# Rotary embedding in a latent-attention stage: half-swap by a TensorE product in place of a VectorE shuffle, and key products of one head each in place of head pairs

**Profiler page.** How to read it: one execution, slowest core, us unless ns; L and a number is a source line. 1 busy time by engine, 2 the same in 40 slices (tenths; PEclk the granted TensorE clock), 3 DMA queues, 4 the chain that set the end, 5 groups by cost and what they waited for, 6 DMA issues and landing times.

```text
span 2289.7 us, 31728 instructions
## 1 busy us (share of the span) xinstructions
PE 2091.5 (91%) x13668; PEld 1457.0 (64%) x13668; DVE 794.9 (35%) x1632; ACT 427.9 (19%) x892; POOL 38.2 (2%) x34
## 2 busy tenths in 40 slices
PE   6999896887989999999899899999898889999998
PEld 4554665677744444444475688887677678648844
DVE  3494468556321111111245345415563320001001
ACT  2200234221311111111134300003412110000001
POOL 1000200000000000000000000000000000000000
PEclk9999876698989999999999999999997889999999
DMA  9610002303569999999656269753200077899696
GB/s 329 228 37 1 1 1 107 117 2 120 210 266 428 426 425 427 427 426 426 274 222 243 68 256 349 285 189 133 75 1 1 1 276 249 312 412 351 256 344 246
DMA packets 161861, 511.87 MB, mean 224 GB/s; under 512 B 9023, under 2 KB 32270, under 8 KB 149070
## 3 DMA queue, kind: packets, MB, share of 16 engines
q1 hardware_dynamic: 146352, 480.46, 53.7%
q10 hardware_dynamic: 15389, 29.67, 3.4%
HBM read 509.06 MB, written 1.05 MB: 223 GB/s over the span
## 4 chain that ended last, share of the span: by engine, by line
PE 83%; DVE 7%; DMA 4%; ACT 4%; issue 2%; SPq 0%; POOL 0%; ACTq 0%; DVEq 0%; POOLq 0%
PE PS L387 34%; PE PS L2405 10%; PE PS L2426 5%; PE PS L2559 4%; PE PS L2320 4%; PE PS L2331 3%; PE PS L2244 3%; DMA work<-in_moe_w_gate_up_dram 2%; PE PS L2510 2%; PE PS L856 1%; PE PS L628 1%; DMA hT<-in_w_ada_dram 1%; PE PS L848 1%; PE PS L636 1%; PE PS L1667 1%
## 5 line engine op out<-in xcount | busy, mean ns | idle before, releaser
L387 PE MATMUL PS<-hT,work 128*128 128x256 f32 x1456 | 334.1, 391 | 4.5 <-ACT hT L918 4.0
L387 PEld LDWEIGHTS PS<-hT,work 128*128 128x128 f32 x1456 | 282.5, 196 | 51.6 <-issue 10.1
L387 PE MATMUL PS<-work 128*128 128x256 f32 (+3 forms) x896 | 267.0, 459 | 2.4 <-DVE work L1975 1.5
L387 PEld LDWEIGHTS PS<-work 128*128 128x128 f32 (+2 forms) x896 | 168.9, 189 | 98.0 <-issue 75.1
L2405 PE MATMUL PS<-work,sq 128*64 128x512 f32 x1024 | 222.6, 593 | 1.3 <-ACT sq L2349 1.3
L387 PE MATMUL PS<-sq,work 128*128 128x128 f32 x1408 | 162.2, 280 | 11.8 <-DMA work<-in_moe_w_gate_up_dram 11.8
L387 PEld LDWEIGHTS PS<-sq,work 128*128 128x128 f32 x1408 | 161.8, 196 | 13.8 <-DMA work<-in_moe_w_gate_up_dram 12.9
L2405 PEld LDWEIGHTS PS<-work,sq 128*64 128x64 f32 x1024 | 76.0, 137 | 144.5 <-issue 144.5
L2426 PE MATMUL PS<-work 128*64 128x512 f32 x512 | 113.4, 595 | 12.1 <-ACT work L2443 12.1
L2559 PE MATMUL PS<-work 128*64 128x512 f32 (+1 forms) x352 | 114.4, 593 | 2.0 <-ACT work L2589 2.0
L2387 DVE COPY work<-PS 128x1024 f32<-128x1024 f32 x22 | 26.9, 1224 | 232.5 <-PE PS L2426 119.2
(11 more groups left out here) (593 smaller groups left out, 2313.9 us busy)
## 6 DMA issues: line engine op xcount, KB each, us to landing
work<-in_ex_gate_dram SPq DMA_DIRECT2D x32, 2048.0 KB, 12.3
work<-in_ex_up_dram SPq DMA_DIRECT2D x32, 2048.0 KB, 15.3
work<-in_ex_down_dram SPq DMA_DIRECT2D x32, 2048.0 KB, 11.1
work<-in_moe_w_gate_up_dram SPq DMA_DIRECT2D x32, 2048.0 KB, 10.4
work<-in_moe_w_down_dram SPq DMA_DIRECT2D x16, 2048.0 KB, 13.2
work<-in_ada_w_dram ACTq DMA_DIRECT2D x14, 2048.0 KB, 11.6
work<-in_moe_w_gate_up_dram SPq DMA_DIRECT2D x16, 1536.0 KB, 13.0
work<-in_ada_w_dram SPq DMA_DIRECT2D x10, 2048.0 KB, 11.6
```

What stands on the lines that cost most here:

```text
L387: ins = pe.matmul(outp, lhs, rhs, start=n == 0, stop=n == len(pairs) - 1, **kw)
```

**Old kernel.**

- Median of 3 runs: 2288.57 us (2282.69 to 2291.45)
- Profiled execution, its own time: 2291.45 us
- Profiled execution, span: 2289.7 us
- TensorE (PE) busy: 2091.5 us, 91% of the span
- VectorE (DVE) busy: 794.9 us, 35%
- ScalarE (ACT) busy: 427.9 us, 19%
- Chain that ended last: PE 83%, DVE 7%, DMA 4%, ACT 4%
- Mean granted TensorE clock: 0.938 of full speed

**Computes.**

```python
def apply_rope(x, pos):                      # x: [..., 32]
    half = QK_ROPE // 2
    inv_freq = ROPE_THETA ** (-jnp.arange(half, dtype=jnp.float32) / half)
    ang = pos.astype(jnp.float32)[:, :, None, None] * inv_freq
    cos, sin = jnp.cos(ang), jnp.sin(ang)
    x1, x2 = xf[..., :half], xf[..., half:]
    out = jnp.concatenate([x1 * cos - x2 * sin, x2 * cos + x1 * sin], axis=-1)

def mla_mixer(h, pos, w_in, q_norm, w_qb, kv_norm, w_kvb, w_out):
    proj = h @ w_in
    q_lat, kv_lat, k_rope = jnp.split(proj, [Q_LORA, Q_LORA + KV_LORA], axis=-1)
    q = (rms_norm(q_lat, q_norm) @ w_qb).reshape(B, S, H, QK_NOPE + QK_ROPE)
    q_rope = apply_rope(q[..., QK_NOPE:], pos)
    kv = (rms_norm(kv_lat, kv_norm) @ w_kvb).reshape(B, S, H, QK_NOPE + V_HEAD)
    k_nope, v = kv[..., :QK_NOPE], kv[..., QK_NOPE:]
    k_rope = apply_rope(k_rope[:, :, None, :], pos)[:, :, 0, :]
    # causal softmax attention over q = (q_nope, q_rope), k = (k_nope, k_rope); then @ w_out
```

**Modification.** The shuffle is replaced by products with a constant 32x32 signed permutation (`rot`), one for the key (an eighth "mla" tile) and one for each query head (16 new "rot" tiles, issued after the queries and before the keys). VectorE multiplies each of these PSUM tiles by the sine table as it empties it, then multiplies the rotary rows of all 16 queries by the cosine in one operation and adds in two. The sine table loses its sign. The key products go one head to a tile, always to partitions 0 to 63, so there are 16 key tiles where there were eight. The wait on `rope` within the scores falls away, since the sums for all queries now come behind one signal that TensorE awaits before the first scores (the same wait for a count of 2, which now also counts the angles' signal and the last sum).

```diff
+    rot = np.zeros((QK, QK))
     half = ROPE // 2
-    turn = np.zeros((P, 1))
-    turn[64:64 + half] = -1
-    turn[64 + half:64 + ROPE] = 1
-    put("turn_sign", turn)
+    for i in range(half):
+        rot[64 + half + i, 64 + i] = -1
+        rot[64 + i, 64 + half + i] = 1
+    put("rot", rot)
...
-                       ("bonus", ["dve"] * 4), ("w_out", ["dve"] * 8), ("mla", ["act"] * 7),
-                       ("q", ["act"] * 16), ("kv", ["act"] * 12), ("mla_out", ["dve"] * 8),
+                       ("bonus", ["dve"] * 4), ("w_out", ["dve"] * 8), ("mla", ["act"] * 7 + ["dve"]),
+                       ("q", ["act"] * 16), ("rot", ["dve"] * 16), ("kv", ["act"] * 20), ("mla_out", ["dve"] * 8),
...
         u = U["mla_q"]
+        rot = const("rot")[RP, RP]
+        o = tile_begin("mla", 7)
+        pe.wait_ge(S["emptied_act"], tile_owner[first_tile["mla"] + 6][1])
+        product(o[RP, 0:N], [(rot, kr[RP, :])]).then_inc(S["tile_full"], 1)
         for h in range(HM):
...
+        for h in range(HM):
+            o = tile_begin("rot", h)
+            pe.wait_ge(S["emptied_act"], tile_owner[first_tile["q"] + h][1])
+            product(o[RP, 0:N], [(rot, qh[RP, h, :])]).then_inc(S["tile_full"], 1)
         arrived(u + 2)
         normed(pe, 7)
         w = unit(u + 2, 2, 2048)
-        for g in range(HP):
-            o = tile_begin("kv", g)
-            for k in range(2):
-                for m in range(2):
-                    h = 2 * g + m
-                    ins = pe.matmul(o[half(m), 0:N], w[:, k, h * P:h * P + 64], kvn[:, k, :], start=k == 0, stop=k == 1)
-            ins.then_inc(S["tile_full"], 1)
+        for h in range(HM):
+            product(tile_begin("kv", h)[0:64, 0:N], [(w[:, k, h * P:h * P + 64], kvn[:, k, :]) for k in range(2)])\
+                .then_inc(S["tile_full"], 1)
...
-        if g == HP // 2:
-            pe.wait_ge(S["rope"], 3)
...
-                act.activation(sinF[RP, :], ang[RP, :], ACT.Sin, scale=const("turn_sign")[RP, :]).then_inc(S["rope_tables"], 1)
+                act.activation(sinF[RP, :], ang[RP, :], ACT.Sin).then_inc(S["rope_tables"], 1)
...
-        for g in range(HP):
-            o = tile_full(act, "kv", g)
-            act.activation(kf[0:64, 2 * g, :], o[0:64, 0:N], ACT.Copy)
-            evac("kv", g, kf[0:64, 2 * g + 1, :], o[64:P, 0:N])
+        for h in range(HM):
+            evac("kv", h, kf[0:64, h, :], tile_full(act, "kv", h)[0:64, 0:N])
...
+        o = tile_full(dve, "mla", 7)
         dve.wait_ge(S["emptied_act"], tile_owner[first_tile["mla"] + 6][1])
-        swapped = [(i + ROPE // 2) % ROPE for i in range(ROPE)]
-        dv.link(dve.stream_shuffle(tmp[RP, 1, :], kr[RP, :], swapped))
         dv.link(dve.tensor_tensor(tmp[RP, 0, :], kr[RP, :], cosF[RP, :], ALU.mult))
-        dv.link(dve.tensor_tensor(tmp[RP, 1, :], tmp[RP, 1, :], sinF[RP, :], ALU.mult))
-        dve.tensor_tensor(kf[RP, :, :], over(tmp[RP, 0, :], HM), over(tmp[RP, 1, :], HM), ALU.add)
-
-        for j, turned in enumerate((xc, sq)):
-            dve.wait_ge(S["emptied_act"], tile_owner[first_tile["q"] + 8 * j + 7][1])
-            q8, t8 = qh[RP, 8 * j:8 * j + 8, :], turned[RP, :, :]
-            dv.link(dve.stream_shuffle(t8, q8, swapped))
-            dve.tensor_tensor(q8, q8, over(cosF[RP, :], HM // 2), ALU.mult)
-            dv.link(dve.tensor_tensor(t8, t8, over(sinF[RP, :], HM // 2), ALU.mult))
-            dve.tensor_tensor(q8, q8, t8, ALU.add).then_inc(S["rope"], 1)
+        dve.tensor_tensor(tmp[RP, 1, :], o[RP, 0:N], sinF[RP, :], ALU.mult).then_inc(S["emptied_dve"], 1)
+        dve.wait_ge(S["emptied_dve"], tile_owner[first_tile["mla"] + 7][1])
+        dv.link(dve.tensor_tensor(kf[RP, :, :], over(tmp[RP, 0, :], HM), over(tmp[RP, 1, :], HM), ALU.add))
+
+        turned = [xc, sq]
+        for h in range(HM):
+            o = tile_full(dve, "rot", h)
+            dve.tensor_tensor(turned[h // 8][RP, h % 8, :], o[RP, 0:N], sinF[RP, :], ALU.mult).then_inc(S["emptied_dve"], 1)
+        dve.wait_ge(S["emptied_dve"], tile_owner[first_tile["rot"] + HM - 1][1])
+        dve.wait_ge(S["emptied_act"], tile_owner[first_tile["q"] + HM - 1][1])
+        dv.link(dve.tensor_tensor(qh[RP, :, :], qh[RP, :, :], over(cosF[RP, :], HM), ALU.mult))
+        for j in range(2):
+            q8 = qh[RP, 8 * j:8 * j + 8, :]
+            ins = dve.tensor_tensor(q8, q8, turned[j][RP, :, :], ALU.add)
+            if j == 0:
+                dv.link(ins)
+        ins.then_inc(S["rope"], 1)
```

More of the change, by code:

```diff
@@ L351, in build @@
     unit_tile["mla"] = [("mla", 3), ("mla", 6)]
-    unit_tile["mla_q"] = [("q", 7), ("q", 15), ("kv", 11)]
+    unit_tile["mla_q"] = [("q", 7), ("q", 15), ("kv", 19)]
     unit_tile["mla_out"] = [("mla_out", 3), ("mla_out", 7)]
@@ L2913, in mla_pe @@
             wv = w.rearrange("p k (h c) -> p k h c", c=P)[:, :, half_ * 8:half_ * 8 + 8, 64:P]
-            product(tile_begin("kv", HP + j), [(kvn[:, k, tt * P:(tt + 1) * P], wv[:, k]) for k in range(2)])\
+            product(tile_begin("kv", HM + j), [(kvn[:, k, tt * P:(tt + 1) * P], wv[:, k]) for k in range(2)])\
                 .then_inc(S["tile_full"], 1)
@@ L2994, in mla_act @@
             evac("q", h, qh[0:QK, h, :], tile_full(act, "q", h)[0:QK, 0:N])
-        for g in range(HP):
-            o = tile_full(act, "kv", g)
-            act.activation(kf[0:64, 2 * g, :], o[0:64, 0:N], ACT.Copy)
-            evac("kv", g, kf[0:64, 2 * g + 1, :], o[64:P, 0:N])
+        for h in range(HM):
+            evac("kv", h, kf[0:64, h, :], tile_full(act, "kv", h)[0:64, 0:N])
         for j in range(4):
-            evac("kv", HP + j, vtk[:, j // 2, (j % 2) * 512:(j % 2) * 512 + 512], tile_full(act, "kv", HP + j))
+            evac("kv", HM + j, vtk[:, j // 2, (j % 2) * 512:(j % 2) * 512 + 512], tile_full(act, "kv", HM + j))
         for i in range(HP + 2):
```

**Forecast.** TensorE was taken to bound the stretch before the scores, with VectorE's rotary work off the path. Rotation products of 7.4 us plus 6.8 us for keys gave 14.2 us on 2288.6, predicted as 2303 us, range 2297 to 2308.

**Outcome.** Change in run time: +1.1%.

The changed kernel took 2307.3 us (median of 4 runs, 2303.9 to 2319.2) where the kernel before took 2285.6 us beside it: a ratio of 1.0106 with a 95% interval of 1.0086 to 1.0127. The ratio is not the quotient of these two medians, which differ by 21.7 us: it rests on 43 runs of the changed kernel, with a mean of 2310.0 us, against a mean of 2285.8 us of the kernel before. By it the change costs 24.2 us (19.7 to 29.0). Slower was forecast, but by 14.2 us, and on the 2288.6 us from which the forecast started the ratio gives 2312.8 us, above the upper bound of 2308.

A forecast was written before the change was run, and what follows sets the result against it.

The forecast's parts named there:

- What bounds the stage: Query, key and value products before the scores: TensorE bounds them; VectorE's rotary work is off the path, its tail hidden.
- The keys: Key products: 64 instructions, one head at a time, take 13.9 us instead of 7.1 us, adding 6.8 us on TensorE.
- The rotations: Added rotation products on TensorE: 17 of 256 columns, two instructions and 0.434 us each, adding 7.4 us.
- a lower clock: Upper side of the forecast: a lower TensorE clock would add a few microseconds; no separate chance given.
- The strongest way to the other side: Single-head key products keep 0.111 us spacing, only the rotations count, time 2296 us, within half a per cent; "same" was 0.23.

**Why the prediction was too low.**

**What bounds the stage: right.** The forecast said that TensorE sets the time through queries, keys and values and that VectorE's rotary work is hidden. After the change the chain is one unbroken run of 61.4 us of TensorE work, and VectorE is done 14.7 us before the scores begin. The three shuffles taken off VectorE returned nothing; the forecast counted two of them, and a few multiplies that in fact stay, in other shapes.

**The keys: right.** The forecast was that two heads in alternation on the two halves of the columns run side by side, at 0.111 us an instruction, and that one head at a time goes back to 0.217 us, 6.8 us more. With that part alone changed in the kernel before, the 64 key instructions took 13.9 us at the full clock, against 7.1 us, and the kernel 7.5 us more (ratio 1.0033, 1.0020 to 1.0045). The Trainium skill, page "TensorEngine Tiling (Array Packing)", section Tiling Modes, says that different tiles of the array can execute matmuls in parallel; the halved spacing of the pairs agrees.

**The rotations: the size of this term was wrong, and this is the step that failed.** The rotations by the 32x32 constant were put at 7.4 us, the spacing of the query products, with the clock at its full level, and so were the keys behind them, at 13.9 us; a lower clock was only named as a possible few microseconds on top. In the trace the 34 rotation instructions took 10.2 us, and the keys behind them 16.5 us in place of 13.9: a granted clock of 0.50 to 0.51 for 10.2 us, 4.3 us into these products, with TensorE busy all the time. A second execution of the same kernel showed the same.

**The main cause, outright.** The change costs some 24 us. Its two additions of TensorE work make up 14.5 us: with the rotations of the queries done by the whole 96x96 constant, so that the clock stays at 1.00, the stage (from its first product to the scores) grew from 42.4 to 57.0 us in the trace, and the kernel took 14.6 us more (ratio 1.0064, 1.0052 to 1.0077), close to the 14.2 us of the forecast. The rest comes with the 32x32 tile: as the change has it, the stage takes 62.1 us, another 5.1 us, because the clock falls to half within these products. That the tile is the cause is shown by two kernels: the larger tile, with the same count of instructions and columns, does not make the clock fall, and with the 32x32 rotations kept and the keys in pairs again it falls all the same (0.50 from 1223.7 to 1229.0 us). Whether the rows, the columns or the place of the 32x32 tile counts is not shown.

**What stays open.** By the timed runs the 32x32 tile costs 9.1 us (1.0104 against 1.0064), about 4 us either way by the two intervals, and the traces place 5.1 us of that in the stage. The rest is not located, but the clocks of the timed runs say of what kind it is. The mean granted clock was 0.942 over 13 runs of the kernel before and over 6 runs with the 96x96 constant, 0.938 over the 48 runs of the changed kernel, and 0.939 over 6 with its rotations kept and the keys in pairs again; with only the keys changed it was 0.940 over 7. As an estimate from these clocks and the spans, with half the clock as the lower level, that is about 286 us at the lower level in the changed kernel against 267 us with the 96x96 constant: some 20 us more, of which the stage holds 10.2, and worth some 10 us where TensorE sets the time.

Single traces cannot place the part outside the stage. Attention behind the stage took 48.1 to 51.1 us in the six traces, and its length goes with the number of short stretches at the lower clock in it: one where it took 48.1 and 48.2 us, two at 49.8, three at 51.0 and 51.1. But the kernel before has one of them too (0.73 from 1235.6 to 1242 us), and the kernel with only the keys changed, which has no 32x32 product, has three.

**The strongest way to the other side** was that single-head keys keep their spacing of 0.111 us. They did not: 13.9 us for 64 instructions, 0.217 us each, in a kernel with only that changed.

**What to carry to other kernels.**

Work moved from an idle engine to the one that bounds the stage costs its full length there, however few its rows: here 17 products with a 32x32 constant replaced shuffles on a VectorE that had time to spare. Heads or blocks that need only half of the array's columns are worth issuing in alternation on both halves; apart they took twice the time here, 13.9 against 7.1 us. And ask of a run of small matmuls what it does to TensorE's clock, for itself and for what follows: price it at the lower level too, or try the same product on a larger zero-padded tile, which cost nothing in spacing here: 7.0 us for the 16 rotations.

**What the hardware showed that was not expected.**

The granted clock fell to half while TensorE had no gap at all, some 4 to 5 us into products of a 32x32 tile, in the three traces that have a run of them (two of the changed kernel, one with its keys in pairs again), and stayed there for about 10 us, well into larger products. With a 96x96 tile of the same columns it stayed at 1.00, and so it did with 13.9 us of products of 128 rows and 64 columns. At the full clock the two tiles have nearly the same spacing, a little over 0.2 us (21 instructions in 4.29 us with the small tile, 33 in 7.00 us with the large one).
